# The product of gate and up written back into the up projection's PSUM bank

**Trace summary.** The page is one execution under the profiler, slowest core; times in us unless marked ns, Lnnn a source line. Parts: engine busy times, 40 slices in busy tenths (PEclk is TensorE's granted clock), DMA queues, the critical chain, the costliest instruction groups (busy, mean ns, idle before and its releaser), DMA issues.

```text
span 2660.9 us, 38138 instructions
## 1 busy us (share of the span) xinstructions
PE 2570.8 (97%) x14312; PEld 2198.7 (83%) x14312; DVE 1508.7 (57%) x1991; ACT 1114.8 (42%) x1886; POOL 1135.7 (43%) x1013
## 2 busy tenths in 40 slices
PE   8999899999999999999999999999999999999998
PEld 8877798787878988778788887878878888999996
DVE  3267237666434357787744567887774354443336
ACT  4365326565222135566532265656554123222222
POOL 3465436755223235456531274556543123242222
PEclk9999999999999999999999999999999999999999
DMA  6687956764446233444254244333524413223221
GB/s 225 192 262 234 338 175 190 222 210 125 128 126 238 80 111 108 116 118 116 79 191 160 88 112 115 109 105 101 165 72 156 174 48 101 82 88 111 90 85 73
DMA packets 211110, 373.93 MB, mean 141 GB/s; under 512 B 30864, under 2 KB 105232, under 8 KB 208880
## 3 DMA queue, kind: packets, MB, share of 16 engines
q1 hardware_dynamic: 210928, 371.50, 45.0%
HBM read 303.34 MB, written 68.09 MB: 140 GB/s over the span
## 4 chain that ended last, share of the span: by engine, by line
PE 82%; DVE 6%; issue 5%; DMA 3%; ACT 2%; POOL 2%; SPq 1%; DVEq 0%; ACTq 0%; POOLq 0%
PE bank L1182 34%; PE bank L1226 18%; PE bank L1132 8%; PE bank L1091 7%; PE bank L1000 5%; PE bank L1046 4%; PE bank L1016 4%; DMA gw_lo_raw<-in_w_in_dram 2%; DVE left L1638 1%; PE bank L1036 1%; PE bank L1114 1%; ACT bank L1305 1%; DVE aT L1629 1%; POOL gw_lo L2079 1%; ACT beta L1304 0%
## 5 line engine op out<-in xcount | busy, mean ns | idle before, releaser
L1182 PE MATMUL bank<-x1T,gw_hi 128*128 128x512 f32 (+1 forms) x3488 | 930.1, 355 | 4.5 <-DVE hT_lo_raw L1723 3.1
L1182 PEld LDWEIGHTS bank<-x1T,gw_hi 128*128 128x128 f32 x3488 | 600.1, 188 | 84.8 <-issue 4.0
L1182 PE MATMUL bank<-x1T,gw_lo 128*128 128x512 f32 (+1 forms) x1744 | 614.3, 352 | 0.0
L2039 POOL TENSOR_TENSOR beta<-beta,left 128x512 f32<-128x512 f32 (+2 forms) x326 | 350.9, 1076 | 366.4 <-DVE left L1638 365.7
L2066 POOL TENSOR_TENSOR gw_lo<-gw_lo_raw,gw_hi 128x1024 fp32r<-128x1024 f32 x88 | 223.4, 2539 | 602.2 <-ACT gw_hi L1360 602.0
L1638 DVE TENSOR_TENSOR_SCAN left<-bank,left,zero_t 128x512 f32<-128x512 f32 (+2 forms) x326 | 363.9, 1116 | 71.6 <-ACT bank L1305 67.1
L1755 DVE TENSOR_TENSOR acc<-bank,acc 128x512 f32<-128x512 f32 x320 | 219.0, 687 | 266.6 <-PE bank L1226 266.2
L1132 PE MATMUL bank<-x1T,gw_hi 128*128 128x256 f32 (+2 forms) x1472 | 355.6, 334 | 12.7 <-DVE x1T L1842 8.7
L1182 PEld LDWEIGHTS bank<-x1T,gw_lo 128*128 128x128 f32 x1744 | 328.2, 188 | 46.9
L1295 ACT ACTIVATE aT<-bank 128x512 fp32r<-128x512 f32 (+2 forms) x326 | 173.8, 533 | 453.0 <-PE bank L1016 385.6
L1226 PE MATMUL bank<-dw_hi,hT_hi 128*128 128x512 f32 x748 | 304.1, 407 | 14.2 <-issue 7.8
(11 more groups left out here) (158 smaller groups left out, 3792.8 us busy)
## 6 DMA issues: line engine op xcount, KB each, us to landing
gw_lo_raw<-in_w_gate_dram SPq DMA_DIRECT2D x88, 512.0 KB, 3.6
gw_lo_raw<-in_w_up_dram SPq DMA_DIRECT2D x88, 512.0 KB, 3.6
dw_lo_raw<-in_w_down_dram SPq DMA_DIRECT2D x88, 512.0 KB, 4.4
gw_lo_raw<-in_w_in_dram SPq DMA_DIRECT2D x64, 512.0 KB, 4.6
k_st<-kT_scratch SPq DMA_DIRECT2D x160, 128.0 KB, 4.3
v_st<-v_scratch SPq DMA_DIRECT2D x80, 256.0 KB, 4.6
q_st<-qT_scratch SPq DMA_DIRECT2D x128, 128.0 KB, 4.1
wo_raw<-in_w_out_dram SPq DMA_DIRECT2D x16, 1024.0 KB, 5.7
```

Of the source, the lines that this page charges most:

```text
L1182: m = pe.matmul(gu_bank(g, n)[:, 0:w], gw[L % 4][a][:, k, :], x1T[x][:, k, first:first + w], start=k == 0 and s == 0, stop=k == KD - 1 and ...
L2039: pool.tensor_tensor(x[:, 0:w], x[:, 0:w], left[n % RL][:, 1:w + 1], ALU.mult).then_inc(a_done, 1)
```

**Old kernel.**

- median of 3 runs: 2663.39 us (2658.53 to 2664.89)
- the profiled execution, its own time: 2662.74 us
- its span in the trace: 2660.9 us
- TensorE matmul busy: 2570.8 us, 97% of the span
- VectorE busy: 1508.7 us, 57%
- ScalarE busy: 1114.8 us, 42%
- GpSimd busy: 1135.7 us, 43%
- gate and up matmuls, high and low weights (L1182): 930.1 + 614.3 us

**Computes.**

```python
h = x @ w_in
a_out = _stick_breaking(q, k_all, v_all, start_pos)
p_out, new_pool = _pool_mix(u, pool_hist, start_pos, pool_w, pool_scale)
x1 = _layer_norm(ALPHA * x + jnp.concatenate([a_out, p_out], axis=-1) @ w_out, ln1_g, ln1_b)
ffn = (jax.nn.silu(x1 @ w_gate) * (x1 @ w_up)) @ w_down      # 1024 -> 2816 -> 1024
y = _layer_norm(ALPHA * x1 + ffn, ln2_g, ln2_b)
```

**Modification.** For all chunks but the last one of a block, the product of silu and up is written into the up bank in place of `hT[e][2]`; ScalarE's copy and VectorE's subtraction read it there. TensorE's next up product into that bank waits for `h_lo` (the low part) where it waited for `prod` (the product). Copy and subtraction now go by the pieces of a block, of which the last block has two.

```diff
+    def in_bank(p, e):
+        return p < PAIRS - 1 or e == 0
+
+    def hidden(p, e, n, cols):
+        return gu_bank(1, n)[:, 0:cols.stop - cols.start] if in_bank(p, e) else hT[e][2][:, cols]
...
                     if g == 1 and pair + e:
-                        pe.wait_ge(prod, 2 * pair + e)
+                        pe.wait_ge(h_lo if in_bank(*((p, 0) if e else ((p - 1) % PAIRS, 1))) else prod, 2 * pair + e)
...
             def hidden_hi(b, p, e):
                 pair = PAIRS * b + p
-                w = XW if b == BLOCKS - 1 else BW
                 act.wait_ge(prod, 2 * pair + e + 1)
-                act.activation(hT[e][0][:, 0:w], hT[e][2][:, 0:w], ACT.Copy).then_inc(h_hi, 1)
+                for n, (first, w) in enumerate(chunks(b)):
+                    cols = slice(first, first + w)
+                    m = act.activation(hT[e][0][:, cols], hidden(p, e, n, cols), ACT.Copy)
+                m.then_inc(h_hi, 1)
...
                 for n, (first, w) in enumerate(chunks(b)):
-                    h = hT[e][2][:, first:first + w]
-                    m = dve.tensor_tensor(h, gu_bank(1, n)[:, 0:w], h, ALU.mult)
+                    cols = slice(first, first + w)
+                    m = dve.tensor_tensor(hidden(p, e, n, cols), gu_bank(1, n)[:, 0:w], hT[e][2][:, cols], ALU.mult)
                 m.then_inc(prod, 1)
...
             def hidden_lo(b, p, e):
                 pair = PAIRS * b + p
-                w = XW if b == BLOCKS - 1 else BW
                 dve.wait_ge(h_hi, 2 * pair + e + 1)
                 packed = b == BLOCKS - 1 and p < PAIRS - 1
-                w = BW if packed else w
-                m = dve.tensor_tensor(hT[e][1][:, 0:w], hT[e][2][:, 0:w], r32(hT[e][0][:, 0:w]), ALU.subtract)
-                if packed:
-                    m = dve.tensor_tensor(hT[e][0][:, LOW_COLS], hT[e][2][:, BW:XW], r32(hT[e][0][:, BW:XW]), ALU.subtract)
+                for n, (first, w) in enumerate(chunks(b)):
+                    cols = slice(first, BW if packed and first + w > BW else first + w)
+                    m = dve.tensor_tensor(hT[e][1][:, cols], hidden(p, e, n, cols), r32(hT[e][0][:, cols]), ALU.subtract)
+                    if packed and first + w > BW:
+                        rest = gu_bank(1, n)[:, BW - first:w] if in_bank(p, e) else hT[e][2][:, BW:XW]
+                        m = dve.tensor_tensor(hT[e][0][:, LOW_COLS], rest, r32(hT[e][0][:, BW:XW]), ALU.subtract)
                 m.then_inc(h_lo, 1)
```

**Forecast.** The prediction took TensorE to bound the kernel, with VectorE's saving off its path and new waits of 4 to 6 us on late low parts: 2663.4 + 5 = 2668 us, +0.2%, range 2658 to 2683.

**Outcome.** Run time stayed within half a per cent, up by 0.34%.

The median goes from 2662.51 us to 2670.48 us over eight runs each; the ratio is 1.0034, with a 95% interval of 1.0024 to 1.0043. The kernel is slower by about 8 to 9 us, a third of a per cent. One of the eight runs after was in a slower state of the chip (2810.38 us at a granted TensorE clock of 0.849, against 0.992 to 0.995 in the others); the ratio leaves it out, and the median without it is 2670.26 us. The profiled execution has a span of 2668.5 us, 7.6 us more than before.

The account below looks back on a forecast made before the run.

Parts of the forecast that it names:

- TensorE bounds, and a new wait costs its full length: TensorE, busy for 97% of the span, almost never waits on hidden values; any new wait of it counts in full.
- VectorE's saving is worth nothing at the end: Low-part subtraction with one PSUM operand: about 0.19 us x 86 = 16 us of VectorE time, off TensorE's path.
- The last block costs nothing: Last block: high and low parts fall into two pieces each, a small cost on engines with room.
- two or three such pairs, 4 to 6 us: Second up projections that wait for a late low part: two or three pairs, 4 to 6 us in all.
- a stretch where a long weight split holds VectorE during output-projection work: Sigmoid at 860.69, low part held back to 862.65 by a 3.42 us weight split: about 2.0 us late.
- the attention stretches, where it saw room: Where attention steps stand between TensorE's matmuls, the low part was to come in time, with no new wait.
- the forecast's own way to a slowdown, ten late pairs: Strongest way to a clear slowdown: late low parts in ten of 33 pairs, 10 x 2.0 = 20 us, 2683 us.
- the example given for room: Attention stretch where the low part ended at 1692.57 and the sigmoid, taken as the gate's end, began at 1693.34.

**Why the prediction was right in its cause and short in its size.**

**The main cause.** The up product's PSUM bank is held longer. TensorE's second up product of a pair used to wait for the product of silu and up; with the change it waits for the low part, which VectorE makes two steps later, behind a weight split and a piece of attention or output-projection work in its list. In eight of the 44 pairs the low part came too late, and TensorE, busy for 97% of the span, stood still for 9.1 us in all. The kernel became 8.0 us slower by the medians (2662.51 to 2670.48 us). With this longer wait alone, and the product left in SBUF, the kernel took 2675.58 us against 2663.20 us; with the low part moved ahead of that split and that piece in the changed kernel it took 2662.92 us, and the wait of the gate and up matmuls on it was gone. With the product in PSUM for the second chunk of each pair alone it took 2660.97 us: there TensorE waits for the low part anyway, ahead of the down products, so the longer hold costs nothing.

**TensorE bounds, and a new wait costs its full length: right.** The eight waits add up to 2.13 + 0.90 + 0.91 + 0.23 + 2.14 + 0.89 + 1.09 + 0.79 = 9.08 us. Nothing gave this back: from just ahead of the first of them to the last block the changed kernel lost 9.7 us against the old one.

**VectorE's saving is worth nothing at the end: right, with a remainder.** The prediction put it at 16 us of VectorE time; VectorE's busy time fell by 1508.7 - 1489.6 = 19.1 us, and the rows of the low part alone by 17.2 us (81.1 to 63.9). With the PSUM source for the second chunk alone, where TensorE waits no longer than before, the time stayed within the measurement (ratio 0.9993, 0.9984 to 1.0001). The shorter subtractions do count for one thing that the prediction left out: they come in time more often. With the long wait and SBUF operands there were eleven late low parts and 11.4 us of waits, with PSUM operands eight and 9.1 us.

**The last block costs nothing: right.** From its first sigmoids to its last the changed kernel is 7.2 to 7.3 us behind the old one, so the additional pieces stay off the path.

**The size: the term "two or three such pairs, 4 to 6 us" is what failed.** It rested on a stretch where a long weight split holds VectorE during output-projection work, at 2.0 us; two such waits came, of 2.1 us each, as forecast (behind a split of gate weights of 3.41 us, and behind one of output-projection weights of 4.50 us). It left out the attention stretches, where it saw room, and six waits of 0.23 to 1.09 us lie there, 4.8 us in all. By count the forecast's own way to a slowdown, ten late pairs, was nearer than two or three, but at 2.0 us each it was priced too high: the eight cost 1.1 us on the mean. So the forecast of 2668 us fell 2.5 us short, and the change came out slower by 0.34% (0.24 to 0.43), about on the line of 0.3% above which the prediction had put a chance of 0.35. The error was in one reading. The prediction took the start of the sigmoid as the mark that the gate product had ended. That holds only where the sigmoid's own row shows that it waited for TensorE. In the example given for room, it had waited for nothing but ScalarE itself. This is that stretch in the timeline of the kernel before (L1182 with `gw_lo` and then with `gw_hi`: the end of the gate product and the start of the up product; L1016: attention's transposes; L1295, L1304 and L1305: attention's activations; rows of other work are left out):

```profile
1690.98 0.40 PE L1182 MATMUL bank<-x1T,gw_lo 128*128 128x512 f32 x1
1691.22 0.60 PE L1016 MATMUL bank<-ident,beta 128*128 128x128 f32 x4
1691.57 0.72 PE L1182 MATMUL bank<-x1T,gw_hi 128*128 128x512 f32 x2
1691.85 0.60 ACT L1295 ACTIVATE aT<-bank 128x512 fp32r<-128x512 f32 x1 [0.22 <-PE bank L1016]
1692.35 0.59 ACT L1304 ACTIVATE beta<-bank 128x512 f32<-128x512 f32 x1
1692.83 0.61 ACT L1305 ACTIVATE bank<-bank 128x512 f32<-128x512 f32 x1
```

The gate product ended at about 1691.4, and the up product began at 1691.57, a full microsecond before the low part was there (1691.90 + 0.67 = 1692.57). The sigmoid came at 1693.34 because three attention activations stood ahead of it on ScalarE, one right behind the other. In the changed kernel this very pair waits 0.89 us, at 1698.09. TensorE's own rows, not those of an engine that follows it, say when the bank is wanted.

**What made the two longest waits long.** The splits that held the low part back were themselves held back. In the old kernel half of the gate weight splits took 1.22 us or less, and half of the output-projection splits 2.29 us or less. Ahead of the two longest waits of the changed kernel they took 3.41 and 4.50 us, 2.2 us more each, and each of the two began while a GpSimd split was running:

```profile
854.97 3.50 POOL L2079 TENSOR_TENSOR dw_lo<-dw_lo_raw,dw_hi 128x1024 fp32r<-128x1024 f32 x1 [0.90 <-ACT dw_hi L1370]
856.15 3.41 DVE L1723 TENSOR_TENSOR gw_lo<-gw_lo_raw,gw_hi 128x1024 fp32r<-128x1024 f32 x1
...
1416.79 2.45 POOL L2079 TENSOR_TENSOR dw_lo<-dw_lo_raw,dw_hi 128x1024 fp32r<-128x1024 f32 x1 [0.90 <-ACT dw_hi L1370]
1416.90 4.50 DVE L1687 TENSOR_TENSOR wo_lo<-wo_raw,wo_hi 128x2048 fp32r<-128x2048 f32 x1
```

Without these 2.2 us the two low parts would have come about in time for TensorE, which waited 2.13 and 2.14 us for them. That is an estimate from these rows; no run takes the GpSimd work away.

**What to carry to other kernels.**

A buffer that is read and then reused in place is held until its last reader is done, so such a change is priced by the wait that moves: from what to what, and how late the new releaser is in its engine's list. Read that lateness from the rows of the engine that will wait, pair by pair, since two sampled stretches, one of them misread, gave about half of the cost here. And look for the releaser's place in its list first: moving one subtraction a step earlier, ahead of work that TensorE wanted later, gave the whole loss back.

**What the runs showed of the hardware.**

The same 512-column subtraction on VectorE takes 0.64 to 0.69 us when it runs undisturbed, with one operand in PSUM or with both in SBUF. With both in SBUF it stretched to as much as 2.90 us while GpSimd ran tensor operations on SBUF; with one in PSUM it never took over 0.70 us in these traces. In the kernel before, 16 of the 86 took over 0.70 us, and each of the 16 began while a GpSimd tensor operation was already running. In 15 of them the length is what was left of that operation plus 0.54 or 0.55 us (the sixteenth's GpSimd row covers two operations). By these rows the subtraction does not run slower beside GpSimd: it stands until the operation is over. In the kernel after, 13 subtractions that read PSUM began inside such an operation in the same way, and none of them stretched. This is such a case in the kernel before, with 2204.95 + 3.21 - 2205.81 = 2.35 us left, and 2.35 + 0.55 = 2.90:

```profile
2204.95 3.21 POOL L2050 TENSOR_TENSOR acc_s<-acc_s,bias 32x1024 f32<-32x1024 f32 x1
2205.81 2.90 DVE L1741 TENSOR_TENSOR hT_lo<-hT_lo_raw,hT_hi 128x512 fp32r<-128x512 f32 x1
```

The Trainium skill has the rule in its page "SBUF — State Buffer", section "Who interferes with whom": a VectorE instruction with two SBUF inputs contends with a GpSimd instruction that reads SBUF, and one with at most one SBUF input, outside its two-port modes, does not. By that rule a PSUM operand takes the subtraction out of the contention, and the traces agree: the longest was 2905 ns from SBUF and 692 ns from PSUM within one and the same execution. TensorE's granted clock in the stretches just behind the two longest waits (2.13 and 2.14 us) was 1.00 of full speed, 2.4 GHz, so no clock was lost on them.
